# Expert results of two token tiles added onto the scaled residual by accumulating transfers

### What is the reference?

```python
def _grouped_moe(x, router_w, router_b, w_gu, w_down):
    ...
    for e in range(N_EXPERTS):
        gu = t @ w_gu[e]
        h = jax.nn.silu(gu[:, :D_EXPERT]) * gu[:, D_EXPERT:]
        out = out + combine[:, e:e + 1] * (h @ w_down[e]).astype(F32)
    return out.astype(x.dtype).reshape(bsz, seq, dm)

def _trunk(...):
    for i in range(DEPTH):
        ...
        x = _layer_norm(ALPHA * x + mix, ln1_g[i], ln1_b[i])
        ffn = _grouped_moe(x, router_w, router_b, moe_w_gu[i], moe_w_down[i])
        x = _layer_norm(ALPHA * x + ffn, ln2_g[i], ln2_b[i])
    return x
```

### Which lines change?

Tiles 0 and 1 are read back and added as before. For tiles 2 and 3 ScalarE multiplies the residual by ALPHA in place in SBUF (`residual_scaled`; tile 2 in the step of expert 14, tile 3 just before the step of expert 15). GpSimd then issues, for each of the two tiles, two transfers that read 128 rows of `y_dram` and add them onto that residual; the second of a tile waits until the first has landed. Only then does ScalarE copy the sum into the banks (now with scale 1), and TensorE has no L595 product for these tiles. GpSimd's addition for tile 1 stands behind the issue of the four transfers. The products of `spin(1, 4)` ahead of `first_tile_sum`, whose result nobody reads, are dropped in both layers. The matching edits of the branch that is not entered are left out of the diff below.

```diff
                     sp.wait_ge(s_lo, SPLIT0[layer] + 2 * E)
                     sp.wait_ge(s_dn, 16 * layer + E)
                     sp.wait_ge(s_y0, layer + 1)
-                    sp.wait_ge(s_yt, (NT - 1) * (layer + 1))
+                    sp.wait_ge(s_yt, layer + 1)
                     for r in range(1, ROUNDS):
                         with sp.Fori(0, E) as e:
                             sp.wait_ge(L["free"], e + ((r - 1) * E + 1))
...
                 sp.wait_ge(s_dlo, E * (layer + 1) - 1)
                 for b in range(2):
                     sp.wait_ge(s_sca[b], scattered[b] * (layer + 1))
-                for t in range(NT):
-                    if t == 1:
-                        sp.wait_ge(s_lo, SPLIT0[layer] + 2 * E)
-                    if t == NT - 1:
-                        sp.wait_ge(s_dlo, E * (layer + 1))
-                    results_load(layer, t, s_yb[t])
+                results_load(layer, 0, s_yb[0])
+                sp.wait_ge(s_lo, SPLIT0[layer] + 2 * E)
+                results_load(layer, 1, s_yb[1])
 
             expert_loads(0, 0, True)
             for turn in range(1, 4):
...
                 pe.wait_ge(s_ax, NT * layer + t + 1)
                 for half in halves:
                     place_rows(t, half, near_hot, (near_hi, near_lo), False)
-                    pe.wait_ge(s_yt, (NT - 1) * layer + t)
-                    add_results(t, half)
+                    if t == 1:
+                        pe.wait_ge(s_yt, layer + 1)
+                        add_results(t, half)
                     place_rows(t, half, last_hot, (last_hi, last_lo), True).then_inc(s_ysum, 1)
 
             nothing = lambda c: None
...
                     elif kh == 1:
                         ins.then_inc(s_bank, 1)
 
-            spin(1, 4)
             first_tile_sum(0)
             pe.wait_ge(s_taps, 1)
             open_last(0)
...
             out_projection(1, SPLIT_CONV + 12, chunks_ready)
             router(1)
             late_experts(1, experts(1))
-            spin(1, 4)
             first_tile_sum(1)
             open_last(1)
             for t in range(1, NT):
...
 
             def residual_in_bank(t):
                 return act.activation(ps[:, 2 * t:2 * t + 2, :], x_back[:, t, :].rearrange("p (b n) -> p b n", b=2),
-                                      ACT.Copy, scale=ALPHA)
+                                      ACT.Copy, scale=ALPHA if t < 2 else 1.0)
+
+            def residual_scaled(t):
+                return act.activation(x_back[:, t, :], x_back[:, t, :], ACT.Copy, scale=ALPHA)
 
             def first_residuals(layer):
                 act.wait_ge(s_xb, 16 * (layer + 1))
...
             def last_residuals(layer):
                 act.wait_ge(s_open, 3 * layer + 3)
                 for t in range(2, NT):
+                    act.wait_ge(s_yb[t], 32 * (layer + 1))
                     residual_in_bank(t).then_inc(s_ax, 1)
 
             def experts(layer):
...
                     if left == 2:
                         last_down_hi()
                         near_result_hi()
+                        act.wait_ge(s_xb, 16 * (layer + 1))
+                        residual_scaled(2).then_inc(s_xs, 1)
                     if left > 1:
                         silu(e + 1, (j + 1) % 4)
                     if left > 2:
...
                     step(e, e % 4, e // 4, E - e)
                 act.wait_ge(s_routed, layer + 1)
                 n = act.value_load(most[0:1, 0:1], min_val=0, max_val=T)
+                residual_scaled(3).then_inc(s_xs, 1)
                 step(E - 1, 3, 3, 1)
                 return n
 
...
                 def add_results(t):
                     return pool.tensor_tensor(y_back[t][:, 0, :], y_back[t][:, 0, :], y_back[t][:, 1, :], ALU.add)
 
-                for t in range(1, NT):
-                    pool.wait_ge(s_yb[t], 32 * (layer + 1))
-                    add_results(t).then_inc(s_yt, 1)
+                def results_onto_residual(k, t):
+                    row = k * T + t * P
+                    return pool.dma_start(x_back[:, t, :], target[row:row + P, :], accum_op=ALU.add)
+
+                for b in range(2):
+                    pool.wait_ge(s_sca[b], scattered[b] * (layer + 1))
+                for t in range(2, NT):
+                    pool.wait_ge(s_xs, 2 * layer + t - 1)
+                    results_onto_residual(0, t).then_inc(s_yb[t], 16)
+                for t in range(2, NT):
+                    pool.wait_ge(s_yb[t], 32 * layer + 16)
+                    results_onto_residual(1, t).then_inc(s_yb[t], 16)
+                pool.wait_ge(s_yb[1], 32 * (layer + 1))
+                add_results(1).then_inc(s_yt, 1)
 
                 L = late[layer]
                 pool.wait_ge(s_routed, layer + 1)
```

More of the change, by code:

```diff
@@ L284, in trunk @@
         s_y0 = sem("first_tile_results_added")
+        s_xs = sem("residual_scaled")
         s_yt = sem("tile_results_added")
@@ L450, in late_loads @@
                     sp.wait_ge(L["sca"], 16 * E * (ROUNDS - 1))
-                    for t in range(NT):
+                    for t in range(2):
                         results_load(layer, t, L["y"])
+                    for t in range(2, NT):
+                        sp.wait_ge(s_yb[t], 32 * (layer + 1))
+                    sp.dma_start(x_back[:, 2:NT, :], x_dram[layer][2 * P:T, :].rearrange("(t p) d -> p t d", p=P)
+                                 ).then_inc(L["y"], 16)
             def residual_back(layer):
@@ L1011, in late_experts @@
                     pe.wait_ge(L["xt"], E * (ROUNDS - 1) + 2)
-                    pe.wait_ge(L["ys"], NT)
+                    pe.wait_ge(L["ys"], 3)
             router(0)
@@ L1381, in late_experts @@
                         residual_in_bank(t).then_inc(L["xt"], 1)
+                    act.wait_ge(L["y"], 16 * 5)
+                    for t in range(2, NT):
+                        residual_scaled(t).then_inc(L["xt"], 1)
+                    act.wait_ge(L["ys"], 3)
             late_experts(0, experts(0))
@@ L1984, in late_experts @@
                             dve.wait_ge(L["sca"], n * 16)
-                    dve.wait_ge(L["y"], 32 * NT)
+                    dve.wait_ge(L["y"], 16 * 5)
                     add_results().then_inc(L["ys"], 1)
@@ L2200, in experts @@
                             pool.wait_ge(L["sca"], n * 16)
-                    pool.wait_ge(L["y"], 32 * NT)
-                    for t in range(1, NT):
-                        add_results(t).then_inc(L["ys"], 1)
+                    pool.wait_ge(L["y"], 16 * 5)
+                    add_results(1).then_inc(L["ys"], 1)
+                    pool.wait_ge(L["xt"], E * (ROUNDS - 1) + 4)
+                    n = E * (ROUNDS - 1)
+                    for t in range(2, NT):
+                        for k in range(2):
+                            n += 1
+                            results_onto_residual(k, t).then_inc(L["sca"], 16)
+                            pool.wait_ge(L["sca"], n * 16)
+                    pool.engine_nop().then_inc(L["ys"], 1)
             def conv_remainder(half):
```

### What did one profiled run look like?

The page is one execution under the profiler, slowest core; times in us unless marked ns, Lnnn a source line. Parts: engine busy times, 40 slices in busy tenths (PEclk is TensorE's granted clock), DMA queues, the critical chain, the costliest instruction groups (busy, mean ns, idle before and its releaser), DMA issues.

```text
span 858.1 us, 10046 instructions
## 1 busy us (share of the span) xinstructions
PE 841.4 (98%) x4030; PEld 686.1 (80%) x4030; DVE 574.7 (67%) x729; ACT 428.0 (50%) x431; POOL 147.8 (17%) x132
## 2 busy tenths in 40 slices
PE   9999999999999999999999999999999999999995
PEld 7888888888888678888876988888888678888863
DVE  4532434356765789999987536326666699999978
ACT  4433232343622378888876121122214288888861
POOL 2400000011400113324313300000000223322212
PEclk9999999999999999999999999999999999999998
DMA  9993313112359299999969632320257599999862
GB/s 343 363 356 99 97 52 98 50 50 69 108 216 372 107 366 358 370 343 353 334 224 393 236 102 95 100 96 1 99 215 276 206 377 347 382 350 345 292 261 113
DMA packets 80548, 193.36 MB, mean 225 GB/s; under 512 B 8084, under 2 KB 8272, under 8 KB 80369
## 3 DMA queue, kind: packets, MB, share of 16 engines
q1 hardware_dynamic: 67344, 159.46, 51.6%
q0 software_dynamic: 13152, 33.19, 10.6%
HBM read 178.95 MB, written 29.38 MB: 243 GB/s over the span
## 4 chain that ended last, share of the span: by engine, by line
PE 90%; DVE 7%; ACT 2%; issue 0%; POOL 0%; POOLq 0%; ACTq 0%; DVEq 0%
PE ps L511 61%; PE ps L917 9%; PE ps L858 3%; PE ps L684 2%; PE ps L570 2%; PE ps L669 2%; PE ps L886 1%; DVE xt_lo L1882 1%; DVE w_lo L1444 1%; PE ps L590 1%; PE ps L595 1%; DVE arena L1484 1%; PE ps L901 1%; PE ps L773 1%; PE ps L766 1%; PE ps L528 1%
## 5 line engine op out<-in xcount | busy, mean ns | idle before, releaser
L1444 DVE TENSOR_TENSOR w_lo<-arena,w_hi 128x2048 fp32r<-128x2048 f32 x99 | 227.2, 2297 | 120.6 <-ACT w_hi L1120 119.0
L1120 ACT ACTIVATE w_hi<-arena 128x2048 fp32r<-128x2048 f32 x100 | 191.6, 1916 | 157.0 <-PE ps L511 149.8
L511 PE MATMUL ps<-w_hi,xt_hi 128*128 128x512 f32 x480 | 192.5, 401 | 0.0
L511 PE MATMUL ps<-w_hi,xt_lo 128*128 128x512 f32 x480 | 187.5, 391 | 0.0
L511 PE MATMUL ps<-w_lo,xt_hi 128*128 128x512 f32 x480 | 187.2, 390 | 0.0
L511 PE MATMUL ps<-xt_hi,w_hi 128*128 128x512 f32 (+1 forms) x304 | 116.6, 383 | 0.0
L511 PE MATMUL ps<-xt_hi,w_lo 128*128 128x512 f32 (+1 forms) x304 | 115.1, 379 | 0.0
L511 PE MATMUL ps<-xt_lo,w_hi 128*128 128x512 f32 (+1 forms) x304 | 115.0, 378 | 0.0
L511 PEld LDWEIGHTS ps<-w_hi,xt_lo 128*128 128x128 f32 x480 | 90.1, 188 | 19.1
L511 PEld LDWEIGHTS ps<-w_lo,xt_hi 128*128 128x128 f32 x480 | 90.3, 188 | 17.7
L511 PEld LDWEIGHTS ps<-w_hi,xt_hi 128*128 128x128 f32 x480 | 90.2, 188 | 17.4
(11 more groups left out here) (255 smaller groups left out, 1115.9 us busy)
## 6 DMA issues: line engine op xcount, KB each, us to landing
arena<-in_moe_w_gu SPq DMA_DIRECT2D x64, 1024.0 KB, 15.5
arena<-in_moe_w_down SPq DMA_DIRECT2D x32, 1024.0 KB, 16.5
arena<-in_mlstm_w_in SPq DMA_DIRECT2D x16, 1024.0 KB, 6.8
arena<-in_conv_w_in SPq DMA_DIRECT2D x12, 1024.0 KB, 11.0
expert_out<-ln_b POOLq DMA_DIRECT2D x8, 1024.0 KB, 13.5
arena<-expert_out SPq DMA_DIRECT2D x16, 512.0 KB, 7.4
arena<-in_mlstm_w_out SPq DMA_DIRECT2D x4, 1024.0 KB, 5.1
x_of_experts<-arena SPq DMA_DIRECT2D x8, 512.0 KB, 10.1
```

The lines of the kernel that those rows point to most:

```text
L511: ins = pe.matmul(out, a, b, start=first and n == 0, stop=last and n == 2)
L1120: act.activation(w_hi[:, parity, :], raw(slot), ACT.Copy).then_inc(s_hi, 1)
L1444: dve.tensor_tensor(w_lo[:, parity, :], raw(slot), w_hi[:, parity, :].bitcast(F32), ALU.subtract).then_inc(s_lo, 1)
```

### What were the times without the change?

| | before |
|---|---|
| median of 3 runs | 860.22 us (857.63 to 862.64) |
| profiled execution | 860.29 us, its span 858.1 us |
| busy, whole span | PE 98%, DVE 67%, ACT 50%, POOL 17% |
| 455 to 471 us (seam of layer 0) | PE 16.00 of 16.00 us, ACT 10.18, DVE 12.48, DMA share 1.04, 394 GB/s |
| 832 to 842 us (seam of layer 1) | PE 10.00 of 10.00 us, DMA share 0.56, 220 GB/s |
| 842 to 858 us (end) | PE 6.25 of 16.00 us, DVE 12.79, DMA share 0.32 |

### What did the forecast say?

TensorE was taken to bound both seams, with VectorE the chain at the end, against serial transfer landings in layer 0. Layer 0 4 to 5 us worse and the end 0 to 1 us better gave 864.5 us, range 856 to 873.

### What happened to the run time?

Change in run time: +1.8%.

| | before | after |
|---|---|---|
| median | 859.67 us (857.63 to 862.64, 4 runs) | 875.04 us (873.74 to 877.08, 4 runs) |
| ratio | | 1.0176, 95% interval 1.0149 to 1.0203 |
| span of the profiled execution | 858.1 us | 874.9 us |
| PE, DVE, ACT, POOL busy | 98, 67, 50, 17% | 96, 66, 49, 17% |

The change made the kernel 15.4 us slower. The two traces are compared by landmarks: the last scatter of an expert phase (POOL, before L2152, after L2164), the first product of the convolution (PE, before L1039, after L1042) and the end of the span.

What follows compares the result with a forecast made beforehand.

Steps and rivals of the forecast that it cites:

- Direction: slower: Whole kernel: slower by over 0.5%, chance 0.52; within 0.5% had 0.28, faster by over 0.5% had 0.2.
- Landing of a transfer taken as 7.6 us: Layer 0 seam: a plain 512 KB transfer's 7.6 us; pairs issued from about 450 us land near 458-460 and 466-469 us.
- GpSimd's sum of tile 1 at about 463 us: Layer 0 seam: GpSimd's sum of tile 1 slips to about 463 us, past TensorE's need at 460 us.
- Layer 0 worse by 4 to 5 us: Layer 0 seam: ScalarE's in-order wait makes the convolution 5 us late, with only 0.9 us of saving behind it.
- forecast product time of 476 us: Layer 0 seam: with the last landing at 469 us, the first convolution product starts near 476 us instead of 470.8 us.
- End of layer 1 better by 0 to 1 us: End of layer 1: savings together up to 3 us, mostly offset by the wait blocking ScalarE's roots; 0 to 1 us better.
- A filler product: Both seams: each filler product takes 0.86 us, and dropping it shortens the chain unless something new makes it wait.
- up to 4.3 us of TensorE's work can be saved in layer 0: Layer 0 seam: one filler product and four read-back sums of half tiles go, 0.86 us each, 4.3 us at most.
- VectorE's 3.41 us normalisation of tile 0 at the end would shrink: End of layer 1: normalisation held up by a GpSimd addition should shrink from 3.41 us; the instruction otherwise takes about 1.3 us.
- a faster one of 5 us: Opposite case: accumulating transfers land in some 5 us, ScalarE is free before 463 us, most savings remain: about 854 us.

### Why was the prediction wrong?

The main cause of the 15.4 us (859.67 to 875.04 us) is the wait for accumulating transfers, which in-order engine programs pass on to the convolution and the final normalisation. In layer 0 tile 3's two transfers in series, 12.02 and 9.07 us, are 21 of the 32 us ahead of the convolution. In layer 1 one of 11.48 us is on the chain; behind it come the issue of tile 3's second transfer, GpSimd's sum of tile 1, which stands behind that issue in GpSimd's program, and TensorE. With one such transfer per tile in place of two the kernel took 864.2 us, 10.8 us less; this took away the second landing and GpSimd's wait for its issue together. With the same transfers in the same order but with nothing added it took 869.0 us, 6.0 us less: the addition in transit is about two fifths of the loss, and the waiting for transfers, with the order of the programs behind it, the rest. These two gains overlap and are not to be summed.

Of the 10.5 us between forecast (864.5 us) and measurement about 4 lie in the seam of layer 0 and about 7 at the end of layer 1.

- *Direction: slower.* Right, and by the mechanism forecast: ScalarE's bank copies of tiles 2 and 3, 460.8 us before, came at 471.6 and 476.0 us, and the root of tile 1 and the convolution moved with them.
- *Landing of a transfer taken as 7.6 us, from a plain load of the same queue elsewhere; first pair down at 458 to 460 us, second at 466 to 469 us.* This is the term that was mis-sized. The four transfers of layer 0 took 10.8, 12.0, 7.9 and 9.1 us; the first pair landed at 463.4 and 466.6 us, the second at 471.6 and 476.0 us, 7 us later than the forecast allowed, of which 2.4 us had come about ahead of the seam. The issues themselves came as forecast, but for these 2.4 us (452.6 and 454.6 us, against 450 and 452). Two things were left out. Beside a full set of loads even the plain version of these transfers took 8.9 and 8.7 us, then 7.1 and 7.2. And an accumulating packet took 316 ns where a plain one took 149 to 154 ns.
- *GpSimd's sum of tile 1 at about 463 us, TensorE late by 3 us.* The same error carried on: the sum began at 467.5 us and TensorE stood 7.6 us. Part of it is the order, as the sum stood behind the issue of the second pair; but with the sum moved between those issues, and tile 1's root ahead of the bank copies, the kernel still took 875.2 us, since in layer 0 the landings led to the convolution by other ways.
- *Layer 0 worse by 4 to 5 us.* It was 8.75 us, from 26.98 to 35.73 us. The forecast product time of 476 us was 481.9 us; 2.4 us of that shift came ahead of the seam, the rest is the landings.
- *End of layer 1 better by 0 to 1 us.* This step failed outright: the wait there was put at no more than the savings. The end got 6.4 us longer, 37.0 to 43.45 us. No weight loads run there, yet the first pair landed in 10.0 and 11.5 us, about as slowly as in layer 0. The read-back of tiles 0 and 1 was in flight until 850 us beside it; that this is the reason is not shown. TensorE's first product with tile 1's sum came at 854.87 us, 23.4 us after the last scatter, where it had been 16.8 us (837.84 less 821.07 us).
- *A filler product (`spin`, whose result nobody reads) is 0.86 us of the chain in each seam, and up to 4.3 us of TensorE's work can be saved in layer 0.* Not borne out. With the fillers alone taken out of the kernel before it took 860.34 against 860.33 us. TensorE was busy without a gap, but VectorE and ScalarE ran a chain of nearly the same length beside it: in the kernel before, the weight load ahead of the first convolution product already waited 0.22 us for VectorE. What TensorE saved in layer 0 came back as a wait of 0.81 us for VectorE; the least slack of a neighbour bounds the gain, not the length of what is removed. The 4.3 us as a whole were not tested alone, without any accumulating transfer.
- *VectorE's 3.41 us normalisation of tile 0 at the end would shrink.* It took 2.52 us, as one GpSimd addition was still in its way; TensorE was late with the next tile by then, so nothing came of it.

The range of 856 to 873 us ended 2 us short. It was built on the price of a plain load, and the only other landing that the prediction named was a faster one of 5 us; the slower landing was the risk to be spread for.

### What carries over to other kernels?

An accumulating transfer replaces an addition and a product that cost an engine 1 to 3 us by a landing that took 8 to 12 us here at a busy moment, and this kernel has the second onto a tile wait for the first (whether it must was not tested); it can pay only where that much slack exists, not at a seam where the next stage waits for the tile. Price a transfer from one of the same kind in the same stretch, count the landings in series, and then follow each engine's program past the first wait for them. A busy engine is not the only chain: before counting a removed instruction as gain, look how long the next engines were ready before they were needed.

### What did the runs show of the hardware?

- Accumulating packets of about 3.8 KB took 316 ns beside plain ones of 3.3 KB in 154 ns. In layer 1, with next to no other traffic, the second pair's packets took 343 ns (88.7% of 16 engines' 7.9 us over 327 packets), and with the same transfers made plain a packet took 185 ns in the same place (64.2% of 16 engines' 5.2 us over 289 packets, 843.8 to 849 us). So it is not contention with other loads that makes them slow. The DMA view of the changed kernel from 849 to 856.9 us:

```profile
DMA packets 345, 1.21 MB, mean 153 GB/s; under 512 B 50, under 2 KB 50, under 8 KB 345
...
q0 software_dynamic: 327, 1.14, 88.7%
q1 hardware_dynamic: 18, 0.07, 2.0%
```

- Plain loads beside them were slower. Tile 1's last read-back load took 11.7 us from issue to landing in layer 0 and 11.9 us in layer 1, and with the four transfers made plain 8.0 and 7.4 us. The size of this varied: with one accumulating transfer per tile it took 8.4 and 10.1 us, with the two orders changed 10.8 and 8.1 us.
- Issuing one accumulating transfer kept GpSimd 0.84 to 0.98 us (once 1.19 us, with the two orders changed), a plain one of the same shape 0.53 to 0.58 us.
- VectorE's normalisation instruction, which reads two SBUF operands, took 1.28 us alone and 2.04 to 3.73 us where a GpSimd addition ran. The Trainium skill's page "SBUF — State Buffer" (section "SBUF: two separate sides") says that the two engines share a pair of ports under an exclusive lock when a VectorE instruction has two SBUF inputs, and whoever starts first holds it for the whole instruction. Most rows agree; these are from the kernel with the two orders changed, where the addition ran until 853.27 us and VectorE's instruction ended at 854.37 us, 1.1 us behind it:

```profile
850.62 2.65 POOL L2184 TENSOR_TENSOR arena<-arena 128x1024 f32<-128x1024 f32 x1
...
850.67 3.70 DVE L1497 SCALAR_TENSOR_TENSOR arena<-arena,rstd,ln_b 128x1024 f32<-128x1024 f32 x1
```

One row does not fit the order of the starts: with the transfers made plain, VectorE's instruction began at 463.78 us, 0.29 us ahead of the addition, and still ended at 467.51 us, 1.1 us behind it. GpSimd was issuing a transfer at that moment (463.53 to 464.06 us); whether that held VectorE back is not shown.
